# Gate and up projections of a feed-forward network as seven block products in place of eight, in ten of eleven chunks

## The chip, the cores and the metric

The kernel runs on one core of a Trainium2 chip. The metric is the device time of one execution in microseconds (us). The engines are named as the profile names them: PE multiplies matrices (PEld is its loading of the stationary operand), DVE, ACT and POOL work elementwise, SP issues DMAs. The ACT engine issues some DMAs too.

## What is computed

The reference is one layer of a hybrid decoder for 1024 prompt positions and 64 sample positions, 1088 columns together, all in float32. Attention, a convolution module and an output projection come first and are not touched. The change is in the last two lines of the layer, with D_MODEL = 1024 and D_FF = 2816:

```python
    x = x + mix @ w_out
    h = _rms_norm(x, ffn_norm_g)
    x = x + (jax.nn.silu(h @ w_gate) * (h @ w_up)) @ w_down
```

One of the other outputs matters here: the caches of keys and values of the eight sample sequences are returned, with their old rows copied.

## The kernel before

Everything lies transposed in SBUF: features on the 128 partitions, the 1088 positions along the free axis. Each float32 operand of a matmul is cut into a high part, rounded to the matmul's type, and a low part, the rest, and `mm3` (lines 353 to 357) forms a product from three matmuls: high by high (L355), high by low (L356), low by high (L357). So one product of a 128x128 weight tile costs three matmuls for each block of columns, and each matmul loads its own weights.

**The feed-forward part** goes by 11 chunks of 256 of the 2816 hidden features (two tiles, `f` = 0 and 1). The normed input h lies as `mh` (high) and `ml` (low), eight tiles of 128 features (k = 0 to 7), of which 0 to 3 are in `mh_a`/`ml_a` and 4 to 7 in `mh_c`/`ml_c`. `gate_up` multiplies the gate and the up weights of one chunk with h in three column blocks of 364, 362 and 362 (`BLOCKS`): 2 tiles x 2 sides x 3 blocks x 8 k x 3 = 288 matmuls. For each of the six (f, block) pairs ACT takes the silu of the gate bank (`sg`, L1267), DVE multiplies by the up bank (`pr`, L1687), ACT rounds the product (`ah`, L1272) and DVE forms its low part (`al`, L1690). `down` multiplies a chunk's activations with the down weights: 24 groups of 6 matmuls, 144 in all, and DVE adds each group to `y` (L1705). PE runs `gate_up` of the next chunk before `down` of this one, so that the elementwise work of a chunk lies beside 24 us of other matmuls. The first chunk's `gate_up` stands alone, then a loop with 5 rounds does two chunks each, and the last `down` follows.

**Weights** come from DRAM in pieces of 128x1024 (512 KB) into two buffers `raw`, each load on SP's queue after the piece before it in that buffer is cut. POOL cuts every piece alone: the high part (L642, an addition of zero) and the low part (L644, a subtraction).

**Cache copies**: 16 DMAs from DRAM to DRAM of 2 MB each, on ACT's queue. Six are issued ahead of the first chunk (L1258, L1259), two at the top of each of the five rounds of ACT's loop (L1285, L1286).

**Ahead of the first chunk** the output projection ends with its normalisation: DVE adds to `y`, ACT squares, POOL adds the squares up (L614), PE sums over partitions (L920), and DVE and ACT form 1/rms (L1641, L1235, L1647). Then `normalised` (L1663), ACT's rounding (L1241) and `lo_of` (L1654) make `mh` and `ml`, block by block; the semaphore `e_lo` counts them. `gate_up` of the first chunk starts with block 0 while DVE still works on blocks 1 and 2.

## Time and profile before

| | us |
|---|---|
| median of 3 runs | 1333.93 (1332.3 to 1334.58) |
| the profiled execution | 1337.68 |
| its span | 1335.9 |
| PE busy in it | 1306.2 (98%) |
| DVE, ACT, POOL busy | 661.5, 316.0, 425.4 |
| granted PE clock, mean | 0.989 |

The feed-forward part begins at 538.2 us of the span and takes the remaining 798 us. In it PE is busy from end to end, DVE some 27% of the time, ACT 8%, POOL 36%, and the DMA queues move some 70 GB/s. A matmul's record overlaps the next one's, so its length isn't its price; the price is the distance between the starts of two matmuls. The granted clock is 1.00 at 2.4 GHz and 0.50 at 1.2 GHz.

### The profile page before, as it was taken

How to read it: one execution, taken by the hardware profiler on the slowest of the kernel's cores; microseconds unless marked ns; L12 is line 12 of the kernel's file. 1: busy time of each engine (PE TensorE's matmuls, PEld its weight loads, DVE VectorE, ACT ScalarE, POOL GpSimd, SP SyncE). 2: the span in 40 equal slices, each digit the busy share in tenths (PEclk: the TensorE clock that was granted, in tenths of full speed). 3: DMA queues.
4: the chain of work that ended last, by engine and by line, in shares of the span. 5: the costliest groups of instructions: out<-in, count | busy, mean ns of one | idle time of the engine just before them, and what ended most of it. 6: DMA issues, size and time to landing. Idle time of an engine off the chain costs nothing.

```text
span 1335.9 us, 22621 instructions
## 1 busy us (share of the span) xinstructions
PE 1306.2 (98%) x9120; PEld 1250.1 (94%) x9120; DVE 661.5 (50%) x1258; ACT 316.0 (24%) x716; POOL 425.4 (32%) x280
## 2 busy tenths in 40 slices
PE   9999999999997999999999999999999999999998
PEld 9999888888875899999999999999999999999998
DVE  7598898989884647811414131322223141414134
ACT  7212555445453444411010100000010101010100
POOL 2132432323210044255523424334243252432220
PEclk9899899999997999999999999999999999999999
DMA  8114153534372110782114101411124011410103
GB/s 253 52 52 154 32 165 112 169 113 156 100 246 80 33 64 17 261 291 93 48 48 158 64 32 46 164 46 57 39 87 135 32 48 48 158 64 32 40 1 134
DMA packets 50981, 131.07 MB, mean 98 GB/s; under 512 B 14512, under 2 KB 26928, under 8 KB 50352
## 3 DMA queue, kind: packets, MB, share of 16 engines
q1 hardware_dynamic: 45088, 95.34, 21.4%
q10 hardware_dynamic: 5792, 34.24, 7.5%
q8 instruction: 81, 1.33, 0.4%
q14 instruction: 20, 0.16, 0.0%
HBM read 120.09 MB, written 43.28 MB: 122 GB/s over the span
## 4 chain that ended last, share of the span: by engine, by line
PE 92%; DVE 3%; DMA 2%; issue 1%; ACT 1%; SPq 0%; POOL 0%; DVEq 0%; ACTq 0%; POOLq 0%
PE ps L355 28%; PE ps L357 27%; PE ps L356 27%; PE ps L777 1%; PE ps L746 1%; PE ps L812 1%; PE ps L819 1%; PE ps L796 1%; DMA out_nk_p<-zst 1%; PE ps L756 1%; PE ps L742 1%; DVE rb L1322 1%; PE ps L724 1%; DMA xr<-in_xT 0%; DVE ml_c L1654 0%
## 5 line engine op out<-in xcount | busy, mean ns | idle before, releaser
L642 POOL TENSOR_TENSOR wf<-raw,small 128x1024 fp32r<-128x1024 f32 x60 | 113.9, 1898 | 433.0 <-PE ps L357 423.3
L1687 DVE TENSOR_TENSOR pr<-ps,sg 128x362 f32<-128x362 f32 (+1 forms) x66 | 35.3, 536 | 411.0 <-ACT sg L1267 411.0
L355 PE MATMUL ps<-mh_a,wf 128*128 128x362 f32 (+1 forms) x624 | 208.3, 334 | 5.8 <-issue 2.9
L357 PE MATMUL ps<-mh_a,wf 128*128 128x362 f32 (+1 forms) x624 | 205.6, 329 | 0.0
L356 PE MATMUL ps<-ml_a,wf 128*128 128x362 f32 (+1 forms) x624 | 205.5, 329 | 0.0
L356 PE MATMUL ps<-ml_c,wf 128*128 128x362 f32 (+1 forms) x624 | 204.5, 328 | 0.0
L357 PE MATMUL ps<-mh_c,wf 128*128 128x362 f32 (+1 forms) x624 | 204.4, 328 | 0.0
L355 PE MATMUL ps<-mh_c,wf 128*128 128x362 f32 (+1 forms) x624 | 203.9, 327 | 0.0
L1307 DVE SCALAR_TENSOR_TENSOR uc<-uc,small 128x1024 f32<-128x1024 f32 x240 | 192.8, 864 | 0.3
L1705 DVE TENSOR_TENSOR y<-ps,y 128x362 f32<-128x362 f32 (+1 forms) x264 | 139.3, 534 | 107.9 <-PE ps L357 107.9
L1267 ACT ACTIVATE sg<-ps 128x362 f32<-128x362 f32 (+1 forms) x66 | 31.3, 474 | 620.5 <-PE ps L357 620.5
L357 PE MATMUL ps<-ah,wf 128*128 128x364 f32 (+1 forms) x528 | 174.0, 330 | 0.0
L356 PE MATMUL ps<-al,wf 128*128 128x364 f32 (+1 forms) x528 | 173.7, 329 | 0.0
L355 PE MATMUL ps<-ah,wf 128*128 128x364 f32 (+1 forms) x528 | 173.4, 328 | 0.0
L644 POOL TENSOR_TENSOR wf<-raw,wf 128x1024 fp32r<-128x1024 f32 x60 | 147.4, 2458 | 4.7
L355 PEld LDWEIGHTS ps<-mh_a,wf 128*128 128x128 f32 x624 | 118.0, 189 | 10.3 <-issue 8.2
L357 PEld LDWEIGHTS ps<-mh_a,wf 128*128 128x128 f32 x624 | 118.4, 190 | 0.0
L356 PEld LDWEIGHTS ps<-ml_a,wf 128*128 128x128 f32 x624 | 118.0, 189 | 0.2
L355 PEld LDWEIGHTS ps<-mh_c,wf 128*128 128x128 f32 x624 | 117.9, 189 | 0.0
L357 PEld LDWEIGHTS ps<-mh_c,wf 128*128 128x128 f32 x624 | 117.6, 189 | 0.0
L356 PEld LDWEIGHTS ps<-ml_c,wf 128*128 128x128 f32 x624 | 117.6, 188 | 0.0
L355 PE MATMUL ps<-wq,xh 128*128 128x384 f32 x288 | 101.9, 354 | 1.1 <-DVE glu_a L1359 1.1
(162 smaller groups left out, 2076.5 us busy)
## 6 DMA issues: line engine op xcount, KB each, us to landing
raw<-in_w_stream SPq DMA_DIRECT2D x92, 512.0 KB, 3.6
skt<-in_kT_c SPq DMA_DIRECT2D x32, 384.0 KB, 4.9
sv<-in_v_c SPq DMA_DIRECT2D x32, 384.0 KB, 5.6
xr<-in_xT SPq DMA_DIRECT2D x8, 544.0 KB, 4.4
out_yT<-y SPq DMA_DIRECT2D x8, 544.0 KB, 2.7
y<-in_xT SPq DMA_DIRECT2D x1, 3264.0 KB, 16.4
out_nv_p<-vn SPq DMA_DIRECT2D x32, 64.0 KB, 1.7
out_nk_p<-zst SPq DMA_DIRECT2D x26, 64.0 KB, 1.6
```

Of the source, the lines that this page charges most:

```text
L355: e.matmul(out, wh, mh_, start=first, stop=False)
L356: e.matmul(out, wh, ml_, start=False, stop=False)
L357: return e.matmul(out, wl, mh_, start=False, stop=last)
L642: pool.tensor_tensor(hi(m), src, zeros, ALU.add).then_inc(w_hi, 1)
L644: pool.tensor_tensor(lo(m), src, hi(m).bitcast(F32), ALU.subtract).then_inc(w_lo, 1)
L724: pe.transpose(turned(j), zrows(z)[:, cols], ident[:]).then_inc(z_tr, 1)
L742: pe.matmul(ps[32 * r:32 * r + 32, h * 512:h * 512 + nf], q_[hr[h], i * P + 32 * r:i * P + 32 * r + 32], keys[:, r, :], start=True, stop=True)
L746: last = pe.matmul(bank(h, (i + 1) * P - k0, nf), q_[hr[h], i * P:(i + 1) * P], k_[hr[h], k0:(i + 1) * P], start=True, stop=True)
L1267: act.activation(sg[:, k6 % 2, 0:bn], bank(2 * (k6 % 2), bn), ACT.Silu).then_inc(gu_si, 1)
L1307: dve.scalar_tensor_tensor(out=dst, in0=src, scalar=w, in1=dst, op0=ALU.mult, op1=ALU.add).then_inc(s, 1)
L1687: dve.tensor_tensor(pr[:, k6 % 2, 0:bn], bank(2 * (k6 % 2) + 1, bn), sg[:, k6 % 2, 0:bn], ALU.mult).then_inc(gu_pr, 1)
L1705: dve.tensor_tensor(y[:, oc, b0:b0 + bn], bank(4 + m % 4, bn), y[:, oc, b0:b0 + bn], ALU.add).then_inc(dn_y, 1)
```

## The change

For chunks 1 to 10 the gate product of a chunk is a 256x1024 by 1024x1088 product, split in halves on every axis: W11, W12, W21, W22 (128x512 blocks of the transposed weights; the first index is the tile f) and B11, B12, B21, B22 (512 features x 544 positions of h). Eight block products are replaced by seven (the Winograd form of Strassen's algorithm), and the same for up:

- sums of weights: S1 = W21+W22, S2 = S1-W11, S3 = W11-W21, S4 = W12-S2, each chunk, four for gate and four for up, on POOL;
- sums of inputs, once: T1 = B12-B11, T3 = B22-B12, T2 = B22-T1, T4 = T2-B21, on DVE (`right_sums`), with their cutting on ACT, POOL and DVE, beside the first chunk, which stays a plain product (`first_piece`);
- P1 = W11 B11, P2 = W12 B21, P3 = S4 B22, P4 = W22 T4, P5 = S1 T1, P6 = S2 T2, P7 = S3 T3, run in the order 5, 1, 2, 6, 3, 7, 4 (`PRODUCTS`), each in two blocks of 272 columns with 4 k x 3 = 12 matmuls;
- sums of products, each in two blocks, on DVE (`sum_up`): C11 = P1+P2, U2 = P1+P6, U4 = U2+P5, C12 = U4+P3, U3 = U2+P7, C22 = U3+P5, C21 = U3-P4. ACT copies P1 and P5 to SBUF first (`tA`, `tB`). U4 and C22 read two operands from SBUF, the others one from SBUF and one from PSUM.

The matmuls of a chunk's gate and up are 2 x 7 x 24 = 336 of 272 columns in place of 288 of 362 or 364. The first chunk has 384 of 272 columns. `down` stays as it is. The loop has ten rounds in place of five: PE does the gate products of chunk i+1, `down` of chunk i, the up products of chunk i+1; the last `down` stands behind the loop, right behind the last up products.

Weights come in blocks of 128x512 (256 KB) into four buffers `rawf`, and are cut into a ring of six slots: ACT makes the high part (`block_high`), POOL the sums and the low part (`products_low`, `block_low`). One round takes 18 ring entries: 7 gate products, 4 down blocks, 7 up products (`NWI`). SP loads a set of four blocks when the cuts that still read the buffers are done (`fw_lo`). In ACT's program `block_high` stands five entries ahead of the products; it waits for the block and for the slot. The cache copies are issued at the top of ACT's rounds alone, two in each of the first eight rounds (`copy_cache`). In the normalisation the gain moves from ACT and `lo_of` to `normalised`.

The lines that carry this, cut:

```diff
+TH, SUB = TOK // 2, TOK // 4
+BW = 4 * P
+PRODUCTS = (5, 1, 2, 6, 3, 7, 4)
+PAIR_OF = {5: 4, 1: 0, 2: 2, 6: 4, 3: 0, 7: 2, 4: 0}
+MAKE = (1, 5, 2, 6, 3, 7, 4)
+MADE_FROM = {1: 0, 5: 4, 2: 1, 6: 4, 4: 3, 3: 1, 7: 2}
+SUM_OF = {5: 1, 6: 2, 3: 3, 7: 4}
+SUMS = ("C11", "U2", "U4", "C12", "U3", "C22", "C21")
+NW0, NWI = 8, 18
+NSLOT = 6
+DOWN_BANK = (6, 7, 2, 3)
...
-            with sp.Fori(0, (NCH - 1) // 2) as i:
-                for k in range(12):
-                    n = L0 + k
-                    sp.wait_ge(w_lo, i * 12 + (n - 1))
-                    sp.dma_start(raw[:, RAW_AT[n][0], :], w_stream[ds(i * 12 + n, 1)].rearrange(
-                        "a p c -> (a p) c")).then_inc(raw_in[RAW_AT[n][0]], 16)
+            def block(q, r, i=None):
+                src = w_ffn[4 * q + r] if i is None else w_ffn[ds(i * 12 + (4 * q + r), 1)].rearrange("a p c -> (a p) c")
+                sp.dma_start(rawf[:, r, :], src).then_inc(fw_in[r], 16)
...
+            with sp.Fori(0, NCH - 1) as i:
+                sp.wait_ge(fw_lo, i * NWI + NW0)
+                for r in (2, 3, 0, 1):
+                    block(2, r, i)
+                for r, made in ((1, 5), (0, 6), (2, 6), (3, 7)):
+                    sp.wait_ge(fw_lo, i * NWI + (NW0 + made))
+                    block(3, r, i)
+                for r in range(4):
+                    sp.wait_ge(fw_lo, i * NWI + (NW0 + 7 + r + 1))
+                    block(4, r, i)
...
+            def block_low(p, src, i=None):
+                slot = slot_of(entry_of(p) if i is not None else p)
+                pool.wait_ge(fw_hi, i * NWI + (NW0 + p + 1) if i is not None else NW0 + NWI * (NCH - 1) + p + 1)
+                pool.tensor_tensor(ring[:, slot, 1, :], src, ring[:, slot, 0, :].bitcast(F32),
+                                   ALU.subtract).then_inc(fw_lo, 1)
...
+                pool.wait_ge(fw_in[2], i * 48 + came)
+                pool.wait_ge(fw_in[3], i * 48 + came)
+                pool.tensor_tensor(sm, r2, r3, ALU.add).then_inc(fw_s, 1)
+                low_of(1)
+                low_of(5)
...
+                pool.tensor_tensor(sm, sm, r0, ALU.subtract).then_inc(fw_s, 1)
+                low_of(2)
+                low_of(6)
...
+                pool.tensor_tensor(r1, r1, sm, ALU.subtract).then_inc(fw_s, 1)
+                low_of(3)
+                pool.tensor_tensor(r2, r0, r2, ALU.subtract).then_inc(fw_s, 1)
+                low_of(7)
+                low_of(4)
...
+            with pool.Fori(0, NCH - 1) as i:
+                products_low(0, i)
+                for r in range(4):
+                    block_low(7 + r, rawf[:, r, :], i)
+                products_low(1, i)
...
+                if side:
+                    pe.wait_ge(gu_si, 2 * n + sub + 1)
+                elif th == 0 and f == 0:
+                    pe.wait_ge(e_lo, KT * (sub + 1))
+                elif th == 1 and f == 0:
+                    pe.wait_ge(e_lo, 3 * KT)
+                    pe.wait_ge(e_ms, 3)
+                    pe.wait_ge(e_y, NG)
...
+            def products(side, i):
+                for j, prod in enumerate(PRODUCTS):
+                    made = max(MAKE.index(m) for m in PRODUCTS[:j + 1]) + 1
+                    pe.wait_ge(fw_lo, i * NWI + (NW0 + 11 * side + made))
+                    w = ring[:, slot_of(11 * side + j)]
...
+                            pe.wait_ge(s_c, sums + sum_at("C11", sub))
+                        if prod == 4:
+                        for k in range(4):
+                            kc = slice(k * P, (k + 1) * P)
+                            h, l = right(prod, k, sub)
+                            last = mm3(pe, bank(PAIR_OF[prod] + sub, SUB), w[:, 0, kc], w[:, 1, kc], h, l, k == 0, k == 3)
+                        last.then_inc(s_mm, 1)
...
-            with pe.Fori(0, (NCH - 1) // 2) as i:
+            with pe.Fori(0, NCH - 1) as i:
+                products(0, i)
+                down(i)
+                products(1, i)
+            down()
...
-            for b in range(CP_BEFORE):
-                act.dma_start(nk_s[5 + b, 0:LB, :], cache_k[5 + b]).then_inc(s_cp, 16)
-                act.dma_start(nv_s[5 + b, 0:LB, :], cache_v[5 + b]).then_inc(s_cp, 16)
+            def copy_cache(b):
+                at = ds(b, 1)
+                act.dma_start(nk_s[at, 0:LB, :], cache_k[at]).then_inc(s_cp, 16)
+                act.dma_start(nv_s[at, 0:LB, :], cache_v[at]).then_inc(s_cp, 16)
+            def copy_product(prod, sub, side, i):
...
+                act.activation((tB if prod == 5 else tA)[:, sub, :], bank(PAIR_OF[prod] + sub, SUB),
+                               ACT.Copy).then_inc(t_cp, 1)
+            def after_sum(c, side, i):
+                f, th, sub = PIECES[c]
+                if side == 0:
+                    act.wait_ge(s_c, i * 28 + (14 + piece_at(c)))
+                    act.activation(sg(f, th, sub), sg(f, th, sub), ACT.Silu).then_inc(gu_si, 1)
+                else:
+                    act.wait_ge(gu_pr, i * 8 + (8 + c + 1))
+                    if c == 0:
+                        act.wait_ge(dn_mm, i * NG + NG)
+            def iteration(i, last=False):
+                for x in range(NWI):
+                    side, j = (0, x) if x < 7 else (1, x - 11)
+                    prod = None if 7 <= x < 11 else PRODUCTS[j]
+                    if prod in (5, 1):
+                        for sub in range(2):
+                            copy_product(prod, sub, side, i)
+                    for c in {6: (0, 1), 7: (2, 3), 4: (4, 5, 6, 7)}.get(prod, ()):
+                        after_sum(c, side, i)
+                    p = x + 5
+                    if p < NWI:
+                        block_high(p, i)
+                    elif not last:
+                        block_high(p - NWI, i, 1)
+                    elif p - NWI < 4:
+                        last_down_high(p - NWI)
             root(2)
-            for n, (f, b) in enumerate(FIRST_ORDER):
-                silu(n, 0, f, b)
-                if n == 0:
-                    for k in range(KT):
-            with act.Fori(0, (NCH - 1) // 2) as i:
-                act.dma_start(nk_s[ds(i, 1), 0:LB, :], cache_k[ds(i, 1)]).then_inc(s_cp, 16)
-                act.dma_start(nv_s[ds(i, 1), 0:LB, :], cache_v[ds(i, 1)]).then_inc(s_cp, 16)
...
+            with act.Fori(0, NB_S) as i:
+                copy_cache(i)
+                iteration(i)
+            for i in range(NB_S, NCH - 1):
+                iteration(i, i == NCH - 2)
...
-            def adds(half, i=None):
...
+                    if k:
+                        t4_sum(k - 1)
+                    dve.wait_ge(t_raw, max(6 * k, 1))
+                    dve.tensor_tensor(s3, s3, b12, ALU.subtract).then_inc(t_raw, 1)
+                    if k:
+                        dve.wait_ge(t_raw, 6 * k + 1)
+                    half(0, k)
+                    dve.wait_ge(t_raw, 6 * k + 2)
+                    dve.tensor_tensor(b12, b12, b11, ALU.subtract).then_inc(t_raw, 1)
+                    dve.tensor_tensor(s2, s3, b11, ALU.add).then_inc(t_raw, 1)
+                t4_sum(3)
...
+                dve.wait_ge(gu_lo, i * 8 + 8)
+                for name in SUMS:
+                    for sub in range(2):
+                        sum_up(name, sub, 0, i)
+                for name in SUMS:
+                    for sub in range(2):
+                        sum_up(name, sub, 1, i)
+                    c = {"C11": 0, "C12": 2, "C22": 4, "C21": 6}.get(name)
+                    if c is not None:
+                        mult(c, i)
+                        mult(c + 1, i)
+                    if name == "U4":
+                        low_part(0, i)
+                        low_part(1, i)
+                    if name == "C22":
+                        low_part(2, i)
+                        low_part(3, i)
+                for c in range(4, 8):
+                    low_part(c, i)
+            adds()
```

**ACT, around the top of its loop.** Before, the two copies are followed by the first silu of a chunk (L1267) and its rounding (L1272):

```order
L1285 DMA out_nk_s<-in_cache_k 32x16384
L1286 DMA out_nv_s<-in_cache_v 32x16384
L1264 ISA
L1266 REGISTER_ALU
L1267 ACTIVATE sg<-ps 128x364
L1271 ISA
L1272 ACTIVATE ah<-pr 128x364
```

Now they are followed by the copies of P5 (`tB`) and P1 (`tA`), each in two blocks, and by the high parts of weight blocks (`ring`):

```order
L1439 DMA out_nk_s<-in_cache_k 32x16384
L1440 DMA out_nv_s<-in_cache_v 32x16384
L1504 ISA
L1507 ISA
L1510 ACTIVATE tB<-ps 128x272
L1504 REGISTER_ALU
L1507 REGISTER_ALU
L1510 ACTIVATE tB<-ps 128x272
L1481 REGISTER_ALU
L1490 REGISTER_ALU
L1493 ACTIVATE ring<-rawf 128x512
```

The copies now stand between the weights' cutting of one round and of the next, and the next blocks' high parts stand behind them.

**DVE, the end of a chunk's up half.** Before, the work behind a group of gate and up matmuls is one product and one low part:

```order
L1684 REGISTER_ALU
L1687 TENSOR_TENSOR pr<-ps,sg 128x362
L1690 TENSOR_TENSOR al<-pr,ah 128x362
L1684 REGISTER_ALU
L1687 TENSOR_TENSOR pr<-ps,sg 128x364
```

Now the stretch from U3 (the first row of L2057) over C22 (the second), the products with the silu (L2064) and two low parts (L2014) to C21 (the last row, and one like it behind):

```order
L2057 TENSOR_TENSOR tA<-ps,tA 128x272
L2057 TENSOR_TENSOR tB<-tA,tB 128x272 x2
L2061 REGISTER_ALU
L2064 TENSOR_TENSOR sg<-tB,sg 128x272
L2061 REGISTER_ALU
L2064 TENSOR_TENSOR sg<-tB,sg 128x272
L2014 TENSOR_TENSOR al<-sg,ah 128x272 x2
L2028 REGISTER_ALU
L2057 TENSOR_TENSOR tA<-tA,ps 128x272
```

C21, for which PE's next round waits (bank of P4), stands behind six operations that have both operands in SBUF.

**POOL, one set of weights.** Before, a piece is two operations of 1024 columns, high (L642) and low (L644):

```order
L642 TENSOR_TENSOR wf<-raw,small 128x1024
L643 REGISTER_ALU
L644 TENSOR_TENSOR wf<-raw,wf 128x1024
L641 REGISTER_ALU
L642 TENSOR_TENSOR wf<-raw,small 128x1024
```

Now sums (L688 for S1, L693 for S2) stand among the low parts (L673), all of 512 columns:

```order
L688 TENSOR_TENSOR rawf<-rawf 128x512
L672 REGISTER_ALU
L673 TENSOR_TENSOR ring<-rawf,ring 128x512
L672 REGISTER_ALU
L673 TENSOR_TENSOR ring<-rawf,ring 128x512
L693 TENSOR_TENSOR rawf<-rawf 128x512
```

The high part moved to ACT, and a sum is formed between the low parts of every two blocks.

## Rows read from the trace of the kernel before

**Rows 1.** The page: busy us, share of the span, instructions.
```profile
PE 1306.2 (98%) x9120; PEld 1250.1 (94%) x9120; DVE 661.5 (50%) x1258; ACT 316.0 (24%) x716; POOL 425.4 (32%) x280
```

**Rows 2.** Timeline of PE, one round: start us, length, instruction, [idle before].
```profile
730.75 0.33 PE L357 MATMUL ps<-ah,wf 128*128 128x362 f32 x1
731.72 0.43 PE L355 MATMUL ps<-mh_a,wf 128*128 128x364 f32 x1 [0.64 <-issue]
...
779.41 0.33 PE L355 MATMUL ps<-ah,wf 128*128 128x364 f32 x1
...
803.46 0.33 PE L355 MATMUL ps<-mh_a,wf 128*128 128x364 f32 x1
```

**Rows 3.** Timeline of PE and PEld: a gate group, the projection's 384 columns, transposes.
```profile
700.02 0.33 PE L355 MATMUL ps<-mh_a,wf 128*128 128x362 f32 x1
700.03 0.19 PEld L356 LDWEIGHTS ps<-ml_a,wf 128*128 128x128 f32 x1
...
331.67 0.34 PE L357 MATMUL ps<-wq,xl 128*128 128x384 f32 x1
...
335.31 0.34 PE L357 MATMUL ps<-wq,xl 128*128 128x384 f32 x1
335.49 0.82 PE L777 MATMUL ps<-ident,tb 128*128 128x128 f32 x6
```

**Rows 4.** Timeline around the first chunk's start, PE and DVE.
```profile
538.24 0.33 PE L355 MATMUL ps<-mh_a,wf 128*128 128x364 f32 x1
...
547.98 0.43 PE L355 MATMUL ps<-mh_a,wf 128*128 128x362 f32 x1 [0.98 <-DVE ml_c L1654]
...
548.94 2.42 DVE L1647 RECIPROCAL rstd_c<-rstd_c 128x362 f32<-128x362 f32 x1 [0.57 <-ACT rstd_c L1235]
...
552.96 0.97 DVE L1663 TENSOR_TENSOR yn<-y,rstd_c 128x362 f32<-128x362 f32 x2
...
560.63 0.60 DVE L1654 SCALAR_TENSOR_TENSOR ml_c<-yn,small,mh_c 128x362 fp32r<-128x362 f32 x1 [0.16 <-ACT mh_c L1241]
```

**Rows 5.** Timeline of DVE and POOL, 541 to 549 us.
```profile
541.60 1.16 POOL L614 TENSOR_TENSOR ysq<-ysq 128x362 f32<-128x362 f32 x1 [1.97 <-ACT ysq L1250]
541.86 1.30 DVE L1663 TENSOR_TENSOR yn<-y,rstd_c 128x362 f32<-128x362 f32 x1
542.72 2.19 POOL L557 TENSOR_TENSOR wf<-raw,small 128x1024 fp32r<-128x1024 f32 x1
543.08 4.85 DVE L1654 SCALAR_TENSOR_TENSOR ml_c<-yn,small,mh_c 128x362 fp32r<-128x362 f32 x2
...
544.99 2.54 POOL L559 TENSOR_TENSOR wf<-raw,wf 128x1024 fp32r<-128x1024 f32 x1
```

**Rows 6.** Groups of instructions by form: count | busy us, mean ns | idle before.
```profile
L644 POOL TENSOR_TENSOR wf<-raw,wf 128x1024 fp32r<-128x1024 f32 x60 | 147.4, 2458 | 4.7
...
L1132 ACT ACTIVATE pt<-ps 128x512 f32<-128x512 f32 x24 | 13.5, 602 | 8.0 <-PE ps L777 7.6 <-PE ps L768 0.4
...
L614 POOL TENSOR_TENSOR ysq<-ysq 128x364 f32<-128x364 f32 x7 | 6.8, 970 | 3.8 <-ACT ysq L1250 3.3
```

**Rows 7.** Timeline of ACT's and SP's DMA issues, 708 to 727 us.
```profile
708.73 0.56 ACTq L1285 DMA_DIRECT2D out_nk_s<-in_cache_k  x1
...
711.84 4.66 SPq L513 DMA_DIRECT2D raw<-in_w_stream  x2
```

**Rows 8.** Weight loads, issue to landing: those two, and two without copies (640 to 652).
```profile
DMA to landing us min/median/max: 10.1/11.6/13.1
...
raw<-in_w_stream SPq DMA_DIRECT2D x2, 512.0 KB, 3.8
```

**Rows 9.** Windows: length, busy us (instructions) of PE, PEld, DVE, ACT, POOL, PEclk, DMA.
```profile
473.50:477.00 3.50, 1.61 (x11) 1.35 (x10) 3.50 (x9) 3.50 (x10) 0.00 (x0) 1.00 0.21 84
477.00:480.70 3.70, 3.70 (x15) 3.70 (x14) 3.70 (x13) 2.03 (x9) 0.00 (x0) 0.54 0.00 0
...
546.00:549.00 3.00, 2.02 (x11) 1.44 (x10) 2.43 (x3) 0.58 (x2) 1.53 (x1) 1.00 0.94 350
```

More of the change, by code:

```diff
@@ L34 @@
 PC = 1024
[L35 removed]
+N_PIECES = 2 * CT + 12 + 8
 RAW_AT, _had = [], [0, 0, 0]
@@ L976, in down @@
                     for f in range(2):
[L977 to L978 removed]
+                        w = ring[:, slot_of((7 if i is not None else 0) + 2 * (oc // 4) + f)]
+                        last = mm3(pe, bank(DOWN_BANK[m % 4], bn), w[:, 0, cols], w[:, 1, cols],
+                                   ah[:, f, b0:b0 + bn], al[:, f, b0:b0 + bn], f == 0, f == 1)
@@ L979, in down @@
                     last.then_inc(dn_mm, 1)
-            gate_up(0, 0)
-            with pe.Fori(0, (NCH - 1) // 2) as i:
-                gate_up(6, 0, i)
-                down(0, i)
-                gate_up(12, 1, i)
-                down(1, i)
-            down(0)
+            for side, order in enumerate((FIRST_G, FIRST_U)):
+                for n, (f, th) in enumerate(order):
+                    for sub in range(2):
+                        first_piece(side, f, th, sub)
+                        if side == 0 and n == 0 and sub == 0:
+                            sum_squares(2)
@@ new lines, in _ @@
+            root(2)
+            for k in range(KT):
+                hi_of(KT * 2 + k)
+            for n in range(4):
+                first_silu(n)
+            right_high(0)
+            right_high(1)
+            first_silu(4)
+            first_silu(5)
+            right_high(2)
+            right_high(3)
+            first_silu(6)
+            first_silu(7)
+            first_high(0)
+            first_high(1)
+            block_high(0, None)
+            block_high(1, None)
+            first_high(2)
@@ new lines, in _ @@
+            first_high(3)
+            for k in range(4):
+                t1_high(k)
+            first_high(4)
+            t4_high(0)
+            t4_high(1)
+            first_high(5)
+            block_high(2, None)
+            block_high(3, None)
+            t4_high(2)
+            t4_high(3)
+            first_high(6)
+            first_high(7)
+            block_high(4, None)
+            with act.Fori(0, NB_S) as i:
[3 more added lines that the diff above has]
+                iteration(i, i == NCH - 2)
```

462 lines of the change are left out of this document (315 added, 147 removed).

## Prediction

> **What bounds the kernel now.** The page comes first: PE is busy for 98% of the span [rows 1], so the time is PE's, and what counts is the distance from one matmul's start to the next. The timeline of PE over a round of the loop gives it [rows 2]: 288 gate and up matmuls from 731.72 to 779.41 us, 0.1656 us each, then 144 of `down` to 803.46, 0.167 each. The mean matmul there has 362.7 columns; at the granted clock of 1.00, which is 2.4 GHz, they stream in 0.1511 us, so each matmul costs 0.0145 us more than its columns. The projection's matmuls of 384 columns stand 0.1733 us apart (21 steps from 331.67 to 335.31 [rows 3]), 0.013 more than theirs. Behind a round PE pauses 0.97 us from start to start, 0.8 more than a matmul [rows 2]. Beside this, DVE, ACT and POOL have much room as shares. What has to be asked is whether a chain of their work now ends behind PE.
>
> **Columns and matmuls.** In ten chunks 336 matmuls of 272 columns replace 288. By the fixed part plus the columns one costs 0.1133 + 0.0145 = 0.128 us: 336 x 0.128 = 43.0 against 288 x 0.1656 = 47.7, a gain of 4.7 per chunk, **-47.0** in all. No matmul of 272 columns with cut operands is in the trace. The low bound is the price per column of now, 0.124 (-60 in all). The high one is the line through 362.7 and 384 columns drawn on to 272, 0.133 (-30). I take 0.128, since the fixed part is nearly the same in both rows. The weight load lasts 0.19 us, but the load for the next matmul starts with the present one, at 700.03 and 700.02 [rows 3], and the six transposes, which load 128 columns each, start some 0.11 us apart ((0.82 - 0.27) / 5, with 0.27 the length of one). So a distance of 0.128 leaves room for a load. The first chunk grows: 384 x 0.128 = 49.2 against 47.7, **+1.5**.
>
> The rows show loads running beside matmuls that use all the rows of the array, as every load here does. The Trainium skill ("TensorE: Matmul & The Clock Gate", Part 3, the list of what overlaps) says that a weight load overlaps running matmuls only if it is for other rows, and its section on LDWEIGHTS prices 128 columns at 107 ns. By that rule the 48 more loads of a chunk would cost 5.1 us and eat up the 5.4 us of its columns, and the ten chunks would gain 3 us, not 47. This trace disagrees: a load in series would put 362 columns 0.258 us apart, and they stand 0.166 apart.
>
> **Ten rounds in place of five** have five more pauses of 0.8: **+4.0**.
>
> **The start of the first chunk.** Before, its first 48 matmuls take only column block 0, and DVE has till 546 us to finish block 1; it is late by 1.3 us, with PE's gap at 547.98 [rows 4]. Now PE does one piece of 272 columns, 24 x 0.128 = 3.1 us, to 541.3 and then wants the sum of squares, whose last POOL addition ends at 542.8 [rows 5]: 1.5 idle. The next piece wants block 1's low parts. POOL's long cuts that held DVE's last two back to 547.9 [rows 5] no longer stand there, so they come at about 544.3: 0.9 idle behind the 0.6 of the sums. Three more pieces take PE to 553.6. The last block needs mean, root, the reciprocal of 2.4 and eight normalised tiles, which took 8.2 us (552.96 to 561.23 [rows 4]): from 544.3 that ends at 556.1, 2.5 idle. Together 4.9 against 1.3: **+3.6**. Also, behind an idle stretch of some 2 us (473.5 to 477) the granted clock was 0.54 for 3.7 us [rows 9], 1.7 us lost; behind the 1 us gap at 547 it stayed at 1.00. I charge **+1.7** for the 2.5 us gap.
>
> **The sums of inputs.** `right_sums` is 24 DVE operations of 544 columns behind 556. Two of 362 start 0.45 apart (0.97 for two, the last 0.52 long [rows 4]), so 544 take some 0.65: 16 us. But DVE operations with both operands in SBUF wait while POOL runs: `yn` took 1.30 in place of 0.52 and ended 0.4 behind POOL's addition; the next two took 4.85 together beside two POOL cuts [rows 5]. POOL has ten operations of 1.0 to 1.4 us in that stretch (from 970 ns for 364 and 2458 for 1024 columns [rows 6]: 1.3 for 512). So the sums end between 572 and 583, and the last low part of T4 comes after another dozen alternating steps of ACT and DVE, at 593 to 602. PE is done with the first chunk at 592.6. I take **+8** (bounds 0 and 10) and **+1.7** for the clock behind it.
>
> **The end.** The last `down` now stands right behind the products whose sums it needs. C21, product, ACT's high part, four low parts: some ten steps of 0.35 to 0.45, 3.3 us, where nothing was waited for before: **+3.3** and **+1.7** for the clock, 5.0.
>
> So far: -47.0 + 1.5 + 4.0 + 3.6 + 1.7 + 8 + 1.7 + 5.0 = **-21.5**.
>
> **Inside a round.** Count from the end of P1 in an up half; each product takes 3.07, so P4 ends at 15.4, the next round's P5 starts at 16.2 behind the pause, and its gate half ends at 37.7, where `down` wants its first two cut blocks. The up half's last low part is cut at 2.5 (ACT 0.6 [rows 6], POOL 1.3), so SP loads the next gate blocks, which land at 6 to 7. From there POOL has sums and low parts nearly without a break, 1.3 each, and DVE between U4 (6.7) and C21 has twelve operations with both operands in SBUF. Each that meets POOL waits up to 1.3. Without meeting any, DVE would have C21 at 15.9; meeting one each, C12 comes at 13.1, when P4 wanted it at 12.3, and C21 at 19.9. For P4's waits I take 0.3 per round, **+3**. Behind C21 come its products with the silu (0.7), ACT's high parts (0.45) and ACT's high part of S4's block (0.6), and only then the top of ACT's loop with the two cache copies: at 17.7 to 22, and I take 20.6.
>
> The `down` blocks are loaded only when low parts are cut that come behind that point: all their loads stand behind the copies. A load behind the copies is slow: issued at 711.84, 3.1 us behind the copies of 708.73, it landed 13.1 later, 16.2 behind them, against 3.8 without copies [rows 7, 8]. The first 512 KB are the two blocks that `down` needs. So they land at 36.8; ACT's high part 0.6, POOL's two low parts 2.6, and 0.2 for the hand-overs make 40.2, and PE has waited since 37.7: 2.5 per round (bounds 0 for 17.7, 3.9 for 22). Eight rounds have copies: **+20**. For the clock I charge half of 1.7 each, since this gap lies between one that lowered it and one that didn't [rows 9]: **+6.8**. Before, loads behind copies delayed nobody, because the piece that they brought was wanted a phase later.
>
> The sum is -21.5 + 3 + 20 + 6.8 = **+8.3**. The profiled execution took 1337.7, so 1346.0; the median is 3.7 lower, so **1342**.
>
> **Rivals.**
> - *The covers hold; faster.* If DVE and POOL meet seldom, the copies start at 17.7, the weights come in time, and T4 is ready. Then the 20, 6.8 and 3 are gone, and up to 6 of the 9.7 behind the sums of inputs: -21.5 to -27.5, 1306 to 1312, most likely 1308, and up to 1320 with short waits left. For it: shares of 36% on POOL and 27% on DVE. Against it: the order of copies and loads, which no speed of DVE changes.
> - *The gain is just eaten up.* Waits of 2 us with no loss of clock give -21.5 + 16 + 3, 1331 to 1337.
> - *The wait behind the copies is the full one; slower.* Copies at 22, a wait of 3.9, the clock lowered each time, P4 late by 0.8: -21.5 + 31 + 13.6 + 8 = +31, 1365. The point from which a round is a loss is a wait of some 2 us with its share of the clock.
> - *Matmuls of 272 columns are no cheaper by their columns.* If loads set the pace at 0.14, 3744 x 0.012 = 45 more, 1387. Break-even is 47.7 / 336 = 0.142. Against it: the 0.11 of the transposes.
>
> **How the numbers follow.** Forecast 0.36 (1337 to 1354), covers hold 0.34, eaten up 0.12, full wait 0.13, no cheaper 0.05. A difference of 0.2%, 2.7 us, is about the least that a measurement of this kernel can tell. Faster: 0.34 and 0.02 of the eaten-up case, 0.36. Same: 0.12, the rest of it and the lower edge of the forecast. Slower: 0.52. The range 1305 to 1372 holds the first four cases; since they lie on both sides, the forecast's own is 1337 to 1354.
>
> **What would show it.** Right: 12 matmuls of a product start 0.128 apart; PE idles 2 to 3 us ahead of `down` in the eight rounds with copies, ended by POOL's low part of a ring block, and not in the last two; ACT idles over 10 us ahead of the high part of the first `down` block; DVE's sums of SBUF operands are longer than those with a PSUM operand. Wrong: rounds of 68 us or less, no gap ahead of `down`, or a distance of 0.135 and more.

## The result, and the profile after

The changed kernel takes **1349.4 us** (median of 4, 1344.8 to 1352.2) against 1333.1 for the kernel before on the same chip: ratio 1.0118, 95% interval 1.0087 to 1.0150, so slower by 1.2%. The profiled execution took 1352.2 with a span of 1350.4, where 1337.7 and 1335.9 stood before: 14.5 us more.

The page of the changed kernel, its busy line and its chain, against [rows 1]:

```profile
PE 1271.7 (94%) x9696; PEld 1211.8 (90%) x9696; DVE 858.0 (64%) x1614; ACT 456.3 (34%) x1040; POOL 519.2 (38%) x436
...
PE 61%; issue 15%; POOL 10%; DVE 8%; DMA 3%; ACT 2%; SPq 0%; DVEq 0%; POOLq 0%; ACTq 0%
```

PE is busy 34.5 us less, though it runs 576 matmuls more; so the matmuls did become cheaper, and PE now stands idle for 79 us instead of 30. Its timeline (start us, length, instruction) gives the distances, as [rows 2, 3] did: 21 steps inside a product, 18 in another, and 36 steps of `down`.

```profile
760.58 0.29 PE L442 MATMUL ps<-t,ring 128*128 128x272 f32 x1
...
763.20 0.29 PE L442 MATMUL ps<-t,ring 128*128 128x272 f32 x1
...
815.32 0.29 PE L442 MATMUL ps<-mh_a,ring 128*128 128x272 f32 x1
...
817.59 0.29 PE L442 MATMUL ps<-mh_a,ring 128*128 128x272 f32 x1
...
786.07 0.33 PE L443 MATMUL ps<-al,ring 128*128 128x362 f32 x1
...
791.98 0.33 PE L443 MATMUL ps<-al,ring 128*128 128x362 f32 x1
```

A matmul of 272 columns stands 0.125 us from the next (2.62 / 21) or 0.126 (2.27 / 18); the mean of some 3300 in the loop is 0.1253. Where the idle time lies is told by the waits of PE (engine, tile and line, what it waited for: us in total, times, longest), from 530 us on:

```profile
PE ps L442 <- POOL ring L673: 25.6, 7, 4.0
PE ps L442 <- DVE tA L2057: 12.1, 9, 1.6
PE ps L442 <- DVE t L2004: 6.3, 1, 6.3
PE ps L442 <- DVE al L2014: 3.3, 1, 3.3
PE ps L442 <- DVE ml_c L1944: 2.9, 2, 2.3
PE ps L1064 <- POOL ysq L766: 1.4, 1, 1.4
PE ps L442 <- POOL ring L667: 1.3, 1, 1.3
```

The first line is the first matmul of `down`, waiting for POOL's low part of a weight block, in seven of the ten rounds; the second is P1 at a round's start, waiting for C21 of the round before; the rest is the first chunk and the end. Before, PE's only waits in the loop were four of 0.6 to 0.8 at the rounds' ends, of which [rows 2] shows one; the same view of the kernel before has them in one line:

```profile
PE ps L355 <- issue: 2.9, 4, 0.8
```

In time: a round with copies takes 72.2 to 74.3 us (the copies' starts stand so far apart), where a chunk of the kernel before took 72.1 (half of the 144.2 from 730.75 to 874.93, the next such pause). The ninth round, the first without copies, takes 67.4.

One round's `down` wait, followed back. The timeline of ACT, SP, POOL and PE:

```profile
747.16 0.55 ACTq L1439 DMA_DIRECT2D out_nk_s<-in_cache_k  x1
...
749.16 18.85 SPq L603 DMA_DIRECT2D rawf<-in_w_ffn  x6
...
763.45 0.28 PE L444 MATMUL ps<-t,ring 128*128 128x272 f32 x1
...
764.29 0.63 ACT L1493 ACTIVATE ring<-rawf 128x512 fp32r<-128x512 f32 x1 [12.31 <-DMA rawf<-in_w_ffn]
...
765.00 3.73 POOL L673 TENSOR_TENSOR ring<-rawf,ring 128x512 fp32r<-128x512 f32 x3 [11.49 <-ACT ring L1493]
...
767.55 0.67 PE L442 MATMUL ps<-ah,ring 128*128 128x364 f32 x1 [3.82 <-POOL ring L673]
```

PE is done with the gate half at 763.6 and starts `down` at 767.55. POOL's low parts wait for ACT's high part, and that has waited 12.3 us for a load that SP issued at 749.2, 2 us behind the copies. The DMA view of 750 to 760 us (queue, kind: packets, MB, share of the 16 engines' time) says who had the engines meanwhile; queue 10 holds the copies, queue 1 the weights. Its first line counts the packets of both by size:

```profile
DMA packets 112, 3.24 MB, mean 324 GB/s; under 512 B 16, under 2 KB 16, under 8 KB 64
...
q10 hardware_dynamic: 64, 3.15, 91.2%
q1 hardware_dynamic: 48, 0.10, 3.3%
```

In ten microseconds the copies moved 3.15 MB and the weight loads 0.10; by the same view the loads issued there land 11.9 us behind their issue (median of three). Behind the gap the clock is down. Windows (length, busy us and instructions of PE, PEld, DVE, ACT, POOL, then the granted clock, as in [rows 9]): behind a `down` gap, behind one of the gaps at P1, behind the gap in the first chunk, behind that chunk's end, and behind the gap at the last `down`:

```profile
694.40:698.00 3.60, 3.57 (x12) 3.57 (x13) 0.54 (x1) 2.10 (x6) 2.46 (x2) 0.53 0.69 192
...
745.40:749.00 3.60, 3.57 (x28) 3.57 (x29) 2.43 (x7) 1.72 (x5) 1.51 (x2) 1.00 0.64 218
554.30:558.00 3.70, 3.65 (x17) 3.65 (x18) 3.57 (x6) 2.59 (x7) 0.00 (x0) 0.54 0.02 4
600.10:605.60 5.50, 5.43 (x24) 5.44 (x25) 2.31 (x5) 1.78 (x4) 3.38 (x3) 0.50 0.54 191
1321.00:1326.00 5.00, 4.98 (x21) 4.98 (x22) 1.47 (x3) 0.00 (x0) 0.00 (x0) 0.66 0.00 0
```

Here the gaps of 1.2 to 1.8 us leave the clock at 1.00 (2.4 GHz), and those of 2.5 us and of 3.4 and more are followed by a stretch at half (1.2 GHz). The last section shows gaps of such lengths in another run that are not followed by one.

The wait at P1 has its cause on DVE. The timeline of DVE, POOL and PE around it:

```profile
815.67 2.96 DVE L2064 TENSOR_TENSOR sg<-tB,sg 128x272 f32<-128x272 f32 x2
...
815.41 1.49 POOL L673 TENSOR_TENSOR ring<-rawf,ring 128x512 fp32r<-128x512 f32 x1 [1.36 <-ACT ring L1493]
817.04 1.30 POOL L698 TENSOR_TENSOR rawf<-rawf 128x512 f32<-128x512 f32 x1
...
818.56 0.78 DVE L2014 TENSOR_TENSOR al<-sg,ah 128x272 fp32r<-128x272 f32 x2
819.26 0.77 DVE L2057 TENSOR_TENSOR tA<-tA,ps 128x272 f32<-128x272 f32 x2
...
819.74 0.39 PE L442 MATMUL ps<-mh_a,ring 128*128 128x272 f32 x1 [1.61 <-DVE tA L2057]
```

C21 (the line `tA<-tA,ps`) stands in DVE's list behind two products and two low parts. The two products take 2.96 us, beside two POOL operations. The groups of that line in the loop (count, then ns min/median/max) show what they take elsewhere:

```profile
L2064 DVE TENSOR_TENSOR sg<-tB,sg x20: 429/1522/1531, 668.6 to 1317.0; 128x272 f32<-128x272 f32 x20
L2064 DVE TENSOR_TENSOR sg<-tA,sg x18: 426/428/431, 672.9 to 1255.4; 128x272 f32<-128x272 f32 x18
```

Same operation, same shape: 1.52 where POOL runs (18 of the 20 of `tB`; the last round's two, with POOL idle, took 0.43), 0.43 where it doesn't. Operations with one operand in PSUM take 0.44 beside POOL and without it.

### The profile page after: what moved, and what is told of

It reads as the page before. It is cut to its first block, busy times and chain, and to the rows that moved or that the text cites. A ratio compares the mean times of both kernels' runs of the same rounds, so it can differ in the third digit from the quotient of the medians.

```text
span 1350.4 us, 26331 instructions
## 1 busy us (share of the span) xinstructions
PE 1271.7 (94%) x9696; PEld 1211.8 (90%) x9696; DVE 858.0 (64%) x1614; ACT 456.3 (34%) x1040; POOL 519.2 (38%) x436
## 4 chain that ended last, share of the span: by engine, by line
PE 61%; issue 15%; POOL 10%; DVE 8%; DMA 3%; ACT 2%; SPq 0%; DVEq 0%; POOLq 0%; ACTq 0%
PE ps L442 17%; PE ps L443 17%; PE ps L444 16%; POOL ring L673 6%; DMA rawf<-in_w_ffn 2%; DVE al L2014 1%; DVE sg L2064 1%; PE ps L921 1%; PE ps L890 1%; PE ps L956 1%; PE ps L963 1%; PE ps L940 1%; DMA out_nk_p<-zst 1%; PE ps L900 1%; POOL rawf L698 1%
## 5 line engine op out<-in xcount | busy, mean ns | idle before, releaser
L673 POOL TENSOR_TENSOR ring<-rawf,ring 128x512 fp32r<-128x512 f32 x184 | 243.1, 1338 | 317.0 <-ACT ring L1493 311.3
L1493 ACT ACTIVATE ring<-rawf 128x512 fp32r<-128x512 f32 x180 | 109.7, 625 | 390.3 <-PE ps L444 176.0
L442 PE MATMUL ps<-ah,ring 128*128 128x364 f32 (+1 forms) x528 | 181.1, 343 | 28.9 <-POOL ring L673 25.6
L443 PE MATMUL ps<-al,ring 128*128 128x364 f32 (+1 forms) x528 | 179.2, 339 | 0.0
L444 PE MATMUL ps<-ah,ring 128*128 128x364 f32 (+1 forms) x528 | 178.6, 338 | 0.0
L442 PE MATMUL ps<-mh_a,ring 128*128 128x272 f32 x384 | 113.3, 295 | 22.7 <-DVE tA L2057 12.1
L442 PEld LDWEIGHTS ps<-ah,ring 128*128 128x128 f32 x528 | 105.0, 199 | 30.6 <-POOL ring L673 27.1
L443 PE MATMUL ps<-ml_a,ring 128*128 128x272 f32 x384 | 112.4, 293 | 0.0
L444 PE MATMUL ps<-mh_a,ring 128*128 128x272 f32 x384 | 112.3, 293 | 0.0
L443 PE MATMUL ps<-ml_c,ring 128*128 128x272 f32 x384 | 110.8, 289 | 0.0
L444 PE MATMUL ps<-mh_c,ring 128*128 128x272 f32 x384 | 110.7, 288 | 0.0
L442 PE MATMUL ps<-mh_c,ring 128*128 128x272 f32 x384 | 110.4, 288 | 0.0
L444 PEld LDWEIGHTS ps<-ah,ring 128*128 128x128 f32 x528 | 104.7, 198 | 0.0
L442 PEld LDWEIGHTS ps<-mh_a,ring 128*128 128x128 f32 x384 | 73.9, 193 | 26.0 <-DVE tA L2057 14.1
L444 PEld LDWEIGHTS ps<-mh_a,ring 128*128 128x128 f32 x384 | 73.9, 192 | 0.0
## 6 DMA issues: line engine op xcount, KB each, us to landing
y<-in_xT SPq DMA_DIRECT2D x1, 3264.0 KB, 15.5
```

What stands on the lines that cost most here:

```text
L442: e.matmul(out, wh, mh_, start=first, stop=False)
L443: e.matmul(out, wh, ml_, start=False, stop=False)
L444: return e.matmul(out, wl, mh_, start=False, stop=last)
L673: pool.tensor_tensor(ring[:, slot, 1, :], src, ring[:, slot, 0, :].bitcast(F32), ALU.subtract).then_inc(fw_lo, 1)
L1493: act.activation(ring[:, slot_of(j), 0, :], rawf[:, r, :], ACT.Copy).then_inc(fw_hi, 1)
```

## The experiments

The theory after the result: the matmuls gain all they promised, and it is given back at two places of each round that have nothing to do with matmuls, the loads of `down` behind the cache copies, and C21 behind operations that meet POOL. The main rival: ACT's and POOL's work for `down` is late by itself.

| run | median us | ratio to before, 95% |
|---|---|---|
| the changed kernel | 1349.4 | 1.0118 (1.0087 to 1.0150) |
| `copies_later` | 1307.5 | 0.9791 (0.9765 to 0.9817) |
| `c21_first` | 1340.2 | 1.0039 (1.0018 to 1.0059) |
| `both` | 1292.1 | 0.9675 (0.9649 to 0.9702) |
| `copies_twice` | 1452.0 (one run) | |
| `before_no_copies` | 1334.2 | 0.9998 (0.9984 to 1.0012) |
| `after_no_copies` | 1305.8 | 0.9790 (0.9768 to 0.9812) |
| `both_start` | 1288.8 | 0.9672 (0.9650 to 0.9695) |
| `best` | 1284.3 | 0.9625 (0.9607 to 0.9643) |
| `sums_alone` | 1283.7 | 0.9623 (0.9598 to 0.9649) |
| `t4_early` | 1282.6 | 0.9611 (0.9585 to 0.9637) |
| `alone_t4` | 1283.5 | 0.9622 (0.9599 to 0.9644) |

**The copies later in the round** (`copies_later`).

```diff
                     elif not last:
                         block_high(p - NWI, i, 1)
+                        if copies and p - NWI == 2:
+                            copy_cache(i)
...
             with act.Fori(0, NB_S) as i:
-                copy_cache(i)
-                iteration(i)
+                iteration(i, copies=True)
```

> One edit to the changed kernel: the two cache copies of a round are issued by ACT behind the high part of the third block made for the next gate half, some 61 us into the round, where the gate loads have landed and the `down` loads are not yet issued, instead of at the top of ACT's loop. Theory (the loads of `down` stand behind the bytes of the copies): the seven gaps ahead of `down` of 3.6 to 4.3 us (27 in sum) and the half clock behind them (some 104 matmuls at 0.30 in place of 0.167, 14 us) go; the loads of `down` land in 3 to 4 us; the nine waits of the first product for C21 (13.6 us) stay. 1349 - 27 - 14 = 1308 (1303 to 1314), faster than before. Rival (ACT's and POOL's own pace is late for `down`, the copies only run beside it): gaps of 2 us or more stay, 1330 to 1349. Second rival (the copies now delay the next loads of the ring): a new wait ahead of a gate or up product, over 1349.

Measured 1307.5, 42 us less, as the theory had it. PE's longest two waits in this kernel:

```profile
PE ps L442 <- DVE tA L2058: 12.3, 9, 1.6
PE ps L442 <- DVE t L2005: 6.4, 1, 6.4
```

The line of L673 is gone, the one of C21 stands unchanged. In one round the copies now run from 726.5 to some 742, and SP issues the loads of `down` from 741.3 on, as the last bytes of the copies come through. By the DMA view the four of them land 2.8 us behind their issue (median), where 11.9 stood above. Not one instruction is saved: the same two DMAs stand later in ACT's list.

**C21 first** (`c21_first`).

```diff
-                    c = {"C11": 0, "C12": 2, "C22": 4, "C21": 6}.get(name)
...
+            with dve.Fori(0, NCH - 2) as i:
+                chunk(i, {"C11": (0, 1), "C12": (2, 3), "C21": (4, 5, 6, 7)}, {"U4": (0, 1), "C21": range(2, 8)})
+            chunk(NCH - 2, {"C11": (0, 1), "C12": (2, 3), "C22": (4, 5), "C21": (6, 7)},
+                  {"U4": (0, 1), "C22": (2, 3), "C21": range(4, 8)})
```

(The first table says behind which sum the products with the silu stand, the second where the low parts do.)

> One edit to the changed kernel: in the up half of a round DVE makes C21 right behind C22, and the products with the silu and the low parts that stood between them come after it (the last round keeps the old order, since there they are waited for). Theory (P1 of the next round waits for C21 because DVE's operations on SBUF operands alone stand still beside POOL): the nine waits of 1.1 to 1.7 us (13.6 in sum) go. The cache copies come some 2 us earlier, but `down` is then wanted 1.6 earlier too, so the gap ahead of it stays at 3 to 4 us: 1349 - 14 - 3 = 1332 (1326 to 1338). Rival (the two waits are one chain: what C21 gives back, the gap ahead of `down` gives back too): gap below 2 us, 1315 or less. Second rival (P1 waits for something else at the same time, a low part of POOL): waits stay, 1345 to 1349.

Measured 1340.2: 9 us less, where 17 were expected, and outside the range given. PE's first waits in this kernel:

```profile
PE ps L442 <- POOL ring L673: 35.7, 8, 5.5
PE ps L442 <- DVE t L2004: 6.4, 1, 6.4
```

The nine waits for C21 are gone, so their cause was right, but the wait ahead of `down` grew from 25.6 to 35.7 (0.5 of it in the first round, which had none). Two things were misjudged. The copies came 1.3 us earlier against the start of the round (some 5.0 behind P5's first matmul in place of 6.3), not 2, since `mult(4)` and `mult(5)` still meet POOL and ACT's high parts wait for the products; and the last byte of the copies came 15.5 to 16.9 us behind their issue, where it was 14.9 to 15.9 in the changed kernel (why, no run shows). So a microsecond won ahead of a wait for a transfer was mostly given back at it. Both rivals of its expectation fall too: the gap ahead of `down` did not shrink to 2 us, and nothing else held P1.

**Both** (`both`), the two edits together.

> Both edits: the cache copies later in the round and C21 right behind C22. If the two waits are independent the gains add: 1349 - 41 - 14 = 1294 (1289 to 1299), 3% under the kernel before, with PE without a gap over 0.6 us inside the ten rounds. If one hides the other: 1305 or more.

Measured 1292.1: 57.3 less than the changed kernel, where the two alone gave 41.9 and 9.2. With the copies out of the way what C21 gives back is kept (15.4). In the ten rounds PE's waits are down to one of 0.4 us; the others stand ahead of the loop and behind it.

**The copies twice** (`copies_twice`).

```diff
                 act.dma_start(nv_s[at, 0:LB, :], cache_v[at]).then_inc(s_cp, 16)
+                act.dma_start(spare[0, at], cache_k[at]).then_inc(s_cp, 16)
+                act.dma_start(spare[1, at], cache_v[at]).then_inc(s_cp, 16)
```

> The changed kernel with each cache copy made a second time, into a spare tensor in DRAM, at the same place. Theory (the `down` loads wait until the copies' bytes are through, 4 MB in some 12.5 us): the gap ahead of `down` grows by 12 to 13 us in each of the eight rounds, 1349 + 100 and some 5 to 10 for the clock, 1440 to 1475. Rival (the copies run beside the loads and only the chain on ACT and POOL is late): 1349 to 1362, for eight times the 1.1 us of issuing on ACT.

Measured 1452.0, 103 more. PE's wait ahead of `down`, and ACT's in one round:

```profile
PE ps L443 <- POOL ring L674: 129.2, 8, 17.2
```
```profile
768.73 0.55 ACTq L1440 DMA_DIRECT2D out_nk_s<-in_cache_k  x1
...
798.91 0.63 ACT L1496 ACTIVATE ring<-rawf 128x512 fp32r<-128x512 f32 x1 [24.98 <-DMA rawf<-in_w_ffn]
```

The high part starts 30.2 us behind the first copy in place of 17.1: 13 us more for 4.19 MB more. The wait follows the bytes, and the rival (a chain that is late by itself) falls.

**Without copies** (`before_no_copies`, `after_no_copies`: the lines of the copies are deleted, so both kernels leave out the old rows of the returned caches).

> The kernel before with the cache copies left out (all sixteen; two outputs stay without their first rows). Theory (in the kernel before, loads behind copies delay nobody): no difference, 1331 to 1336. Rival (copies cost the kernel before something too, so that part of the 1.2% was there already): 1328 or less.

> The changed kernel with the cache copies left out, nothing else changed: what the order of copies and `down` loads costs as a whole. Theory: the same as with the copies moved, 1307 (1303 to 1312), no gap ahead of `down`, the nine waits for C21 still there; then block products alone, with nothing in the way of the loads, gain 2% on the kernel before without copies. Rival (moved copies still cost some hidden time): below 1302.

Before: 1334.2 against 1333.8, ratio 0.9998. The copies cost the kernel before nothing, which fits the reason given in the prediction. After: 1305.8, the same as with the copies moved (both 0.979), so moving them hides them as far as these runs can tell. Without copies on either side the block products gain 28 us, 2.1%; the copies' place alone turned that into a loss of 1.2%.

**The start of the loop** (`both_start`, `best`). In ACT's list ahead of the loop:

```diff
             block_high(0, None)
-            block_high(1, None)
+            t1_high(0)
             first_high(2)
             first_high(3)
-            for k in range(4):
+            for k in range(1, 4):
                 t1_high(k)
+            block_high(1, None)
...
             first_high(5)
-            block_high(2, None)
-            block_high(3, None)
             t4_high(2)
             t4_high(3)
+            block_high(2, None)
+            block_high(3, None)
```

> Copies later and C21 first, and in ACT's list ahead of the loop the high parts of T1 and of the last half of T4 stand ahead of the high parts of three block products. Theory (the 6.6 us ahead of the loop end with a chain of ACT and DVE that stands in a queue behind POOL's first block sum): T1's low parts start some 2.4 us earlier, T4's last two come ahead of two more steps; the gap falls from 6.6 to 2 to 3.5 us, 1292 - 4 = 1288 (1285 to 1290). Rival (DVE itself is the bound, since its operations stand still beside POOL): gap of 6 or more, 1291 to 1294.

1288.8, with the wait ahead of the loop at 3.9 in place of 6.3: between the two theories' gaps, in the range of time of the first, but the intervals of this and `both` overlap.

`best` adds, in POOL's list, `split(6)` and `split(7)` ahead of `right_low(1)`, and another order of the last `down`. With that order goes a third edit, in DVE's list for the last chunk: two more low parts come behind C22, ahead of C21.

```diff
+LAST = [2, 5, 8, 11, 0, 1, 3, 4, 6, 7, 9, 10] + list(range(12, 24))
...
-                pe.wait_ge(gu_lo, 8 * NCH if i is None else i * 8 + 8)
-                for m in range(NG):
+                pe.wait_ge(gu_lo, 8 * NCH - 2 if i is None else i * 8 + 8)
+                for n, m in enumerate(LAST if i is None else range(NG)):
...
+                    if n == 4 and i is None:
+                        pe.wait_ge(gu_lo, 8 * NCH)
...
-                  {"U4": (0, 1), "C22": (2, 3), "C21": range(4, 8)})
+                  {"U4": (0, 1), "C22": (2, 3, 4, 5), "C21": (6, 7)})
```

> The edits of the run above, and two more: POOL cuts the last two blocks of the first chunk ahead of three of the four right-hand sums, and the last `down` begins with the block of 362 columns of its first four rows, which needs no part of C21. Theory: PE's wait of 1.6 to 3 us in the first chunk's up half goes, and the 3.3 us ahead of the last `down` with 1.7 for the clock behind it: 1288 - 7 = 1281 (1277 to 1285). Rival (each wait only moves to the next step of the same chain): 1286 or more.

1284.3, inside the range. Its waits from 530 us on:

```profile
PE ps L443 <- DVE t L2009: 5.6, 1, 5.6
PE ps L443 <- DVE ml_c L1949: 2.9, 2, 2.3
...
PE ps L443 <- DVE al L2019: 1.2, 1, 1.2
```

The end gained (3.3 to 1.2, and no slow stretch behind it). The wait for the cuts is gone, but the wait ahead of the loop is up by 1.7: there the rival was right, the chain behind the sums ends when it ended, and PE only comes to it earlier.

**DVE's sums alone** (`sums_alone`), the meeting of DVE and POOL by itself:

```diff
-            right_low(0)
             pool.wait_ge(s_mm, 6)
             split(6)
             split(7)
+            pool.wait_ge(t_raw, 24)
+            right_low(0)
             right_low(1)
```

> The kernel of the run `best` with one edit: POOL cuts the last two blocks of the first chunk first and takes up its own low parts of T2 and T3 only when all 24 sums of DVE are made. It measures the meeting of DVE and POOL by itself. Theory (an operation of DVE with all operands in SBUF waits for POOL's running one): outside the four cuts the 24 operations start 0.64 us apart, some four of them 1.6, and the whole, 26 to 27 us from first to last there, takes 18 to 20. Rival (544 columns in SBUF simply take DVE so long): 26 to 27 as there. Of the time little: the chain behind the sums waits for PE's twelfth piece anyway and then meets POOL's low parts, 1284 with 3 to either side.

The same operation of DVE, 544 columns, all operands in SBUF, first in `best`, then in `sums_alone`, with POOL's operations in the same stretch:

```profile
556.31 1.88 DVE L1978 SCALAR_TENSOR_TENSOR h<-y,small,rstd_c 128x544 f32<-128x544 f32 x1
558.11 1.87 DVE L1998 TENSOR_TENSOR hk<-hk 128x544 f32<-128x544 f32 x1
...
555.83 1.77 POOL L711 TENSOR_TENSOR t3l<-t,t3h 128x544 fp32r<-128x544 f32 x1 [18.08 <-DVE hk L1984]
557.57 1.84 POOL L711 TENSOR_TENSOR t2l<-t,t2h 128x544 fp32r<-128x544 f32 x1
```
```profile
555.38 0.78 DVE L1979 SCALAR_TENSOR_TENSOR h<-y,small,rstd_c 128x544 f32<-128x544 f32 x1
556.08 0.71 DVE L1999 TENSOR_TENSOR hk<-hk 128x544 f32<-128x544 f32 x1
...
557.79 2.51 POOL L666 TENSOR_TENSOR ring<-rawf,small 128x512 fp32r<-128x512 f32 x1 [20.96 <-PE ps L445]
```

1.88 and 1.87 beside POOL, 0.78 and 0.71 without it (POOL's cut begins at 557.79, when both are over). The 24 sums take 19.8 us in place of 26.7 (first start to last end), and only four of them over 1.5 us, those beside the cuts. The theory gave 18 to 20. The time stays, 1283.7: what follows waits for PE's twelfth piece, and then meets the low parts that POOL now makes later.

**T4 earlier** (`t4_early`, and `alone_t4` with the edit above).

```diff
-            first_high(4)
-            t4_high(0)
-            t4_high(1)
-            first_high(5)
-            t4_high(2)
-            t4_high(3)
+            for k in range(4):
+                t4_high(k)
+            first_high(4)
+            first_high(5)
```

> The kernel of the run `best` with one edit: T4's four high parts (ACT) and low parts (DVE) come right behind T1's low parts, ahead of the products of the last four pieces. Theory (the gap ahead of the loop, 5.9 us in `best`, is the length of that queue): the last low part comes some 3 us earlier, gap 2 to 3.5, 1281 (1279 to 1283). Rival (the products that now come later are what the loop waits for): gap of 5 or more, 1284 or more.

> Both edits on the kernel of the run `best`. If the sums made alone let the chain of T1 and T4 start earlier: gap ahead of the loop under 2 us, 1279 (1276 to 1282). If POOL's low parts, now later, meet that chain or keep the loop's first blocks waiting: 1281 or more.

1282.6 and 1283.5, not to be told from `best`. PE's longest wait in `t4_early`:

```profile
PE ps L443 <- DVE sg L2014: 5.0, 1, 5.0
```

It changed its name, from T4's low part to a product with the silu (PE's loop waits for six of them), and nearly kept its length: by the gap the rival was right, in `alone_t4` too (5.2). By the time alone `t4_early` would fit the theory's range, but a difference of 1.7 us from `best` is not clear of the noise. What would take these 5 us away stays open.

## Why the prediction was right, and where not

The time was forecast as 1342, in 1337 to 1354; it is 1349. Its mechanism, a gain of the matmuls that is lost again to `down` waiting behind the copies, is what the runs show. But that the time is as near as it is was luck, because two errors nearly cancel: the rounds lost 28 us more than forecast, and the matmuls, the pauses and the part ahead gained 22 to 23 more. The terms, against the profiled execution:

| term | forecast | measured |
|---|---|---|
| ten chunks' matmuls | -47.0 | -55 (336 x 0.1253 = 42.1 against 288 x 0.1653, the mean of all rounds before, = 47.6) |
| first chunk's columns | +1.5 | +0.4 (384 x 0.1253 against 47.7) |
| `down`'s matmuls | 0 | -4 (0.1644 in place of 0.1669, 1584 times) |
| round pauses | +4.0 | -4 (the four of before are gone too) |
| start of the first chunk | +5.3 | +7 (gaps of 7.0 against 1.9, clock 1.8) |
| sums of inputs | +9.7 | +9 (6.5, and 24 matmuls at 0.233 in place of 0.125) |
| the end | +5.0 | +5 |
| waits for DVE in a round | +3 | +15 (nine gaps of 13.6 in sum, 1.5 on the matmuls behind them) |
| `down` behind the copies | +20 | +27 |
| clock in the rounds | +6.8 | +15.5 |
| ahead of the feed-forward | 0 | -1.5 (it begins at 536.7, not 538.2) |
| sum | +8.3 | +14.4 (by the executions 14.5) |

*Columns and matmuls.* The step took 0.128 and named 0.124 as its low bound; 0.1253 is nearer to the bound. The fixed part taken as 0.0145 from [rows 2] is 0.012 at 272 columns. The rival "no cheaper" is out. The Trainium skill's rule that a weight load overlaps only for other rows ("TensorE: Matmul & The Clock Gate", Part 3, the list of what overlaps) is contradicted more sharply here than before: a load of 0.19 us in series with 0.113 of columns would put matmuls 0.30 apart, and they stand 0.1253 apart.

*Pauses.* They were charged per round, as if a round's end cost 0.8. No such pause is in the changed kernel, with ten rounds in place of five. So the pause of [rows 2] did not come with a round's end as such. It did not come from the copies either, since `before_no_copies` has the same four; what made it stays open.

*Start, sums, end.* All three were right to 2 us. Inside the first, a wait came that no step had: 1.3 for POOL's cuts of the last two blocks, which stand behind its low parts of the sums. The sums end at 581.1, inside 572 to 583, and `sums_alone` shows the reason that the step gave.

*Waits inside a round.* This is the step that failed. The meeting of DVE and POOL was seen, and even C21 at 19.9, but the wait was sought at P4, for C12, at 0.3 a round. It is at the next round's P1, for C21, and 1.5 a round: the forecast let the next round start at 16.2 and P1 at 19.3, so its own number for C21 was 0.6 late already, and the step looked only at the products of the half before. `c21_first` and `both` show the cause.

*`down` behind the copies.* Right in place and kind, and nearly in count: seven rounds of 3.4 to 4.2 where eight were forecast, none without copies. The first round has none because its copies start early: ACT comes to them straight from its work ahead of the loop, 1.9 us behind P5's first matmul, not 6. The size came out near the upper bound of 3.9, since the copies start 6.0 to 6.5 us behind P5's first matmul where 4.4 was taken, and the load lands some 17 behind them (taken: 16.2); against it, PE is itself 1.2 to 1.8 late at P1. ACT, with 12.3 us of idle time ahead of the high part, is what the forecast said would show it. The Trainium skill says that each DMA engine goes round its queues packet by packet ("DMA: Bandwidth & Descriptors", Queues, rings and completion order). By that the shares follow the packets' sizes. The trace agrees: of the 64 packets on the copies' queue 16 are under 512 B, so 48 carried 3.15 MB, 64 KB each, and 48 packets on the weights' queue carried 0.10 MB, 2 KB each.

*Clock.* Charged half of 1.7 for each of eight gaps, 6.8; the seven cost 15.5. Each gap of 3.4 to 4.2 was followed by 11, 18 or 19 slow matmuls, most of them at 0.30 in place of 0.165. The gap was taken as lying between one of 1 us that cost nothing and one of 2 that did; at 3.8 it doesn't.

*The rivals.* "The covers hold" was placed at 1306 to 1312: that is what `copies_later` and `after_no_copies` measure (1307.5, 1305.8), with the waits at P1 still in. So the price of the order of copies and loads, given as 20 + 6.8, is 42. The full-wait rival, 1365, is what the rounds did: it had a gap of 3.9, 13.6 for the clock and 8 for P4, and the rows have 3.8, 15.5 and 15. The time came out lower only because the other terms did.

## What to carry to other kernels

A change that saves engine time also brings every deadline forward, and what arrives by DMA doesn't come earlier for it: list for each transfer what now stands ahead of it on the DMA engines, in bytes, and put bulk copies where no load is due for as long as they last. Two lines of an ACT list were worth 42 us here, one and a half times what the block products gain without copies (28 us). When one term of such a sum is a chain on DVE, count its operations that have all operands in SBUF as long as the POOL operation beside them, and look for who waits in the next round too.

## What the runs showed of the hardware

- In the rows shown of the changed kernel and of `best`, a DVE operation with all operands in SBUF that begins while a POOL operation runs ends only behind it: 1.52 in place of 0.43 us for 272 columns, 1.87 in place of 0.71 for 544; with one operand in PSUM it doesn't wait (0.44 both ways). The Trainium skill states it ("SBUF — State Buffer", Who interferes with whom: two SBUF inputs against a POOL operation that reads SBUF), and the trace agrees. It isn't always DVE that is held up: POOL's cut at 557.79 in `sums_alone`, shown above, began in the middle of a row of DVE operations and took 2.51, where the longest of its line in `best` takes 1.52, and the next two operations of DVE beside it kept 0.72.
- 4.19 MB of copies from DRAM to DRAM last 14.5 to 17 us from their issue, and weight loads beside them get 0.10 MB in 10 us.
- Length alone doesn't decide on the clock: behind a gap of 2.5 us in the first chunk of the changed kernel it fell (0.54 above), and behind one of 3.0 in that of `copies_later` it stayed. The gap ahead of the last `down` is as long in both, 3.3 and 3.4 by the waits; it fell behind the first (0.66 above) and stayed behind the second:

```profile
572.70:576.20 3.50, 3.50 (x28) 3.50 (x29) 3.50 (x3) 0.66 (x1) 3.50 (x2) 1.00 0.60 174
1275.90:1279.40 3.50, 3.50 (x21) 3.50 (x22) 1.34 (x3) 0.00 (x0) 0.00 (x0) 1.00 0.00 0
```

So the 15.5 us that the clock cost in the rounds are what these seven gaps cost, not a price by length.

- A gap of 17 us (`copies_twice`) is followed by no more slow matmuls than one of 4: 10 to 19 a round, 11 in the window here (0.58 over 4.1 us, then 1.00).

```profile
715.90:720.00 4.10, 4.03 (x15) 4.03 (x16) 0.75 (x2) 2.20 (x6) 2.50 (x3) 0.58 0.74 196
720.00:724.00 4.00, 4.00 (x26) 4.00 (x25) 2.19 (x5) 0.63 (x1) 2.39 (x2) 1.00 0.17 60
```

- The matmuls of `down`, whose columns did not change, stand 0.1644 us apart in place of 0.1669. No run was made on it, and the cause is not shown.
